# One panel of the queries' weights held for both tiles, a ring of 14 rows, and sums in the residual itself

## What was changed

The panel `("query", 0)` is loaded into a buffer of its own (`held`) in the first tile's turn of a layer and read from there in both; the three other query panels and all other panels are loaded per tile as before. The ring has 14 rows, and since 256 is no multiple of 14, the ring position of a beat now counts over all turns (`place`). VectorE's sums of v rows go into the residual `x` itself, and `acc` with its copy per turn is gone. The arrays `cand` and `one` of the routing share one buffer, and `fg` is 512 columns shorter.

```diff
-RING = 16
+RING = 14
...
-ACC_AT = 20
...
 def sums_done(turn, n):
-    return turn * (1 + SLOTS // 4) + 1 + n // 4 + 1
+    return turn * (SLOTS // 4) + n // 4 + 1
...
+def place(turn, beat):
+    return (turn * BEATS + beat) % RING
...
-W_ORDER = [(turn, *name) for turn in range(TURNS) for name in panels_of(turn)]
-W_N = {name: (n % 2, n // 2) for n, name in enumerate(W_ORDER)}
+HELD = ("query", 0)
+W_ORDER = [(turn, *name) for turn in range(TURNS) for name in panels_of(turn) if name != HELD or turn % TILES == 0]
+W_SLOTS = [name for name in W_ORDER if name[1:] != HELD]
+W_N = {name: (n % 2, n // 2) for n, name in enumerate(W_SLOTS)}
...
-        fg = sb("fg", [P, 9728])
+        fg = sb("fg", [P, 9216])
+        held = sb("held", [P, KT * PANEL])
         keep = sb("keep", [P, 3072])
-        acc = sb("acc", [P, D])
...
-        one_ = sb("one", [P, 2, TOPK, TOPK])
+        one_ = cand_
...
-            for n, name in enumerate(W_ORDER):
+            n = -1
+            for name in W_ORDER:
+                if name[1:] == HELD:
+                    if name[0]:
+                        ps, use = PP_N[(name[0] - 1, *HELD)]
+                        sp.wait_ge(pp_full[ps], use + 1)
+                    src = A["pk_w_q"][name[0] // TILES].rearrange("(k p) (n c) -> n p k c", p=P, c=PANEL)[HELD[1]]
+                    sp.dma_start(held[:, :].rearrange("p (k c) -> p k c", k=KT), src).then_inc(held_in, 16)
+                    continue
+                n += 1
                 slot, _ = W_N[name]
                 if n >= 2:
-                    before = W_ORDER[n - 2]
+                    before = W_SLOTS[n - 2]
...
-                    r = beat % RING
+                    r = place(turn, beat)
...
             def weight(name, kt=KT):
 
+                if name[1:] == HELD:
+                    pe.wait_ge(held_in, 16 * (name[0] // TILES) + 16)
+                    return held[:, :].rearrange("p (k c) -> p k c", k=kt)
...
-                if beat == ACC_AT:
-                    dve.tensor_copy(acc[:, :], x[:, t, :]).then_inc(vd_used, 1)
...
-                    dve.scalar_tensor_tensor(acc[:, :], ring[:, r, :], act_v[:, t, n:n + 1], acc[:, :],
+                    dve.scalar_tensor_tensor(x[:, t, :], ring[:, r, :], act_v[:, t, n:n + 1], x[:, t, :],
                                              ALU.mult, ALU.add).then_inc(vd_used, 1)
...
-                dve.tensor_tensor(x[:, t, :], VA[:, :], acc[:, :], ALU.add).then_inc(x_done, 1)
+                dve.tensor_tensor(x[:, t, :], VA[:, :], x[:, t, :], ALU.add).then_inc(x_done, 1)
```

More of the change, by code:

```diff
@@ L363, in trunk @@
         half_used = sem("half_used")
+        held_in = sem("held_in")
         pp_full = [sem(f"pp_full{s}") for s in range(2)]
@@ L561, in background @@
                 done = products_done(turn, n)
-                pe.wait_ge(land[beat % RING], landed(turn, beat))
+                pe.wait_ge(land[place(turn, beat)], landed(turn, beat))
                 pe.wait_ge(diag_ready, done)
@@ L565, in background @@
                     last = pe.matmul(VA[:, c * PANEL:(c + 1) * PANEL], diag[:, (done - 1) % DIAGS, :],
-                                     ring[:, beat % RING, c * PANEL:(c + 1) * PANEL], start=(n == 0),
+                                     ring[:, place(turn, beat), c * PANEL:(c + 1) * PANEL], start=(n == 0),
                                      stop=(n == SLOTS - 2), skip_group_check=True)
@@ L1144, in background @@
                     dve.wait_ge(w_ready, turn * HEADS + n // TOPK + 1)
-                    dve.wait_ge(vd_used, sums_done(turn, n) - 1)
-                    dve.scalar_tensor_tensor(acc[:, :], ring[:, r, :], act_v[:, t, n:n + 1], acc[:, :],
+                    if sums_done(turn, n) > 1:
+                        dve.wait_ge(vd_used, sums_done(turn, n) - 1)
+                    dve.scalar_tensor_tensor(x[:, t, :], ring[:, r, :], act_v[:, t, n:n + 1], x[:, t, :],
                                              ALU.mult, ALU.add).then_inc(vd_used, 1)
```

## The program it belongs to

```python
def _peer_ffn(h, w_q, sub_keys, u, v):
    ht = h.reshape(T, D)
    qh = (ht @ w_q).reshape(T, PK_HEADS, 2, PK_DQ // 2)          # w_q: 1024 x 2048
    s = jnp.einsum('thcd,hcnd->thcn', qh, sub_keys)
    s_a, i_a = lax.top_k(s[:, :, 0], PK_TOPK)
    s_b, i_b = lax.top_k(s[:, :, 1], PK_TOPK)
    ...
    top_s, sel = lax.top_k(cand_s, PK_TOPK)
    idx = jnp.take_along_axis(cand_i, sel, axis=-1)
    gate = jax.nn.softmax(top_s, axis=-1)
    # for each token and each of its 8 x 16 experts:
    act = jax.nn.gelu(jnp.einsum('td,thkd->thk', hb, u[ib]), approximate=False)
    return jnp.einsum('thk,thkd->td', gb * act, v[ib])

for layer in range(4):
    x = x + mixer[layer % 3](rmsnorm(x, mix_norm[layer]))
    x = x + _peer_ffn(rmsnorm(x, ffn_norm[layer]), ...)
```

## The kernel as it stood

| what | value |
|---|---|
| time, median of 3 runs | 3492.29 us (3491.3 to 3493.01) |
| the profiled execution's own time | 3498.42 us |
| its span in the trace | 3496.6 us |
| PE busy | 2706.8 us (77%) |
| VectorE (DVE) busy | 2411.3 us (69%) |
| GpSimd (POOL) busy | 2030.2 us (58%) |
| ScalarE (ACT) busy | 709.6 us (20%) |
| DMA moved | 1353.23 MB, mean 387 GB/s |
| gathers (software queue) | 1074.26 MB, 77.9% of 16 engines' span |
| SyncE's queue (weights) | 262.22 MB, 20.1% of 16 engines' span |

### Profiler output for the unedited kernel

How to read it: one execution, slowest core, us unless ns; L and a number is a source line. 1 busy time by engine, 2 the same in 40 slices (tenths; PEclk the granted TensorE clock), 3 DMA queues, 4 the chain that set the end, 5 groups by cost and what they waited for, 6 DMA issues and landing times.

```text
span 3496.6 us, 29457 instructions
## 1 busy us (share of the span) xinstructions
PE 2706.8 (77%) x9449; PEld 1481.4 (42%) x9449; DVE 2411.3 (69%) x5053; ACT 709.6 (20%) x1436; POOL 2030.2 (58%) x2062
## 2 busy tenths in 40 slices
PE   7668788687877787778887787877778787794668
PEld 5564345234533345443354433545335444451223
DVE  2489856886669776684566846567877688678764
ACT  2122222222122121111111111122222222121111
POOL 0054755557565574644556446564675637667776
PEclk9689989899898998989899999888999889997889
DMA  7299999999999999999999999999999999999999
GB/s 264 72 359 401 409 401 404 405 402 405 399 406 402 390 408 398 407 401 401 404 397 406 396 402 404 388 407 386 400 406 399 407 380 408 401 386 410 378 410 370
DMA packets 431095, 1353.23 MB, mean 387 GB/s; under 512 B 35376, under 2 KB 35616, under 8 KB 430944
## 3 DMA queue, kind: packets, MB, share of 16 engines
q0 software_dynamic: 295280, 1074.26, 77.9%
q1 hardware_dynamic: 129712, 262.22, 20.1%
q10 hardware_dynamic: 5952, 14.88, 1.2%
HBM read 1350.17 MB, written 1.05 MB: 386 GB/s over the span
## 4 chain that ended last, share of the span: by engine, by line
DMA 44%; PE 28%; DVE 13%; POOL 10%; issue 5%; ACT 1%; DVEq 0%; SPq 0%; POOLq 0%; PEldq 0%; ACTq 0%
DMA ring<-in_pk_v,idx 25%; PE VA L565 13%; POOL ring L544 10%; DMA ring<-in_pk_u,idx 9%; DMA wring<-in_hg_w_in 7%; PE PP L626 6%; DVE ring L1140 5%; PE PP L632 3%; PE PP L701 2%; DMA wring<-in_rt_w_out 1%; PE PP L809 1%; PE PP L658 1%; DMA wring<-in_rt_w_in 1%; DVE nidx L1411 1%; PE TP L601 1%
## 5 line engine op out<-in xcount | busy, mean ns | idle before, releaser
L565 PE MATMUL VA<-ring,diag 128*128 128x512 f32 x3072 | 1549.6, 648 | 482.0 <-DMA ring<-in_pk_v,idx 480.2
L1140 DVE CUSTOM_DVE_ANT_0 ring<-ring,HP 128x1024 f32<-128x1024 f32 x1024 | 1231.8, 1219 | 603.9 <-DMA ring<-in_pk_u,idx 589.3
L544 POOL DMA_INDIRECT ring<-in_pk_v,idx x1024 | 1017.4, 994 | 832.6 <-PE VA L565 475.6
L544 POOL DMA_INDIRECT ring<-in_pk_u,idx x1024 | 1007.0, 983 | 619.1 <-issue 258.6
L565 PEld LDWEIGHTS VA<-ring,diag 128*128 128x128 f32 x3072 | 590.2, 203 | 1288.9 <-DMA ring<-in_pk_v,idx 660.2
L626 PE MATMUL PP<-hT,wring 128*128 128x128 f32 x3584 | 452.9, 290 | 105.9 <-DMA wring<-in_hg_w_in 60.2
L626 PEld LDWEIGHTS PP<-hT,wring 128*128 128x128 f32 x3584 | 448.2, 207 | 140.3 <-DMA wring<-in_hg_w_in 55.4
L1146 DVE SCALAR_TENSOR_TENSOR acc<-ring,act_v,acc 128x1024 f32<-128x1024 f32 x256 | 328.8, 1284 | 258.8 <-DMA ring<-in_pk_v,idx 252.4
L876 ACT ACTIVATE diag<-ident,act_v 128x128 f32<-128x128 f32 x768 | 283.2, 395 | 1033.0 <-PE VA L565 820.8
L632 PE MATMUL PP<-wring,hT 128*128 128x512 f32 x800 | 373.4, 622 | 43.9 <-DMA wring<-in_hg_w_in 23.4
L632 PEld LDWEIGHTS PP<-wring,hT 128*128 128x128 f32 x800 | 158.8, 201 | 255.1 <-issue 196.5
(11 more groups left out here) (206 smaller groups left out, 1616.6 us busy)
## 6 DMA issues: line engine op xcount, KB each, us to landing
wring<-in_hg_w_in SPq DMA_DIRECT2D x32, 2048.0 KB, 19.5
wring<-in_pk_w_q SPq DMA_DIRECT2D x32, 2048.0 KB, 20.3
wring<-in_rt_w_in SPq DMA_DIRECT2D x24, 2048.0 KB, 20.4
wring<-in_at_w_in SPq DMA_DIRECT2D x18, 2048.0 KB, 20.2
wring<-in_hg_w_out SPq DMA_DIRECT2D x8, 2048.0 KB, 21.4
ring<-in_pk_u,idx POOLq DMA_INDIRECT x1024, 16.8
ring<-in_pk_v,idx POOLq DMA_INDIRECT x1024, 16.9
wring<-in_rt_w_out SPq DMA_DIRECT2D x8, 2048.0 KB, 19.7
```

What stands on the lines that cost most here:

```text
L544: pool.indirect_dma_start(ring[:, r, :], None, src, bass.IndirectOffsetOnAxis(ap=idx[:, turn % TILES, n:n + 1], axis=0), element_offset=tu ...
L565: last = pe.matmul(VA[:, c * PANEL:(c + 1) * PANEL], diag[:, (done - 1) % DIAGS, :], ring[:, beat % RING, c * PANEL:(c + 1) * PANEL], star ...
L1140: dve.tensor_tensor_reduce(ring[:, r, :], ring[:, r, :], HP[:, :], 1.0, 0.0, ALU.mult, ALU.add, act_v[:, t, n:n + 1]).then_inc(u_used, 1)
```

## Expected

The prediction took the kernel to be bound by its DMA engines once the gathers run. Its terms summed as 3492.3 - 21.0 (panel bytes) + 8 (shorter ring) = 3479 us, 0.4% faster, range 3468 to 3491 us.

## Measured

The kernel now needs 0.5% less time.

The changed kernel takes 3477.91 us (median of 5 runs, 3475.26 to 3480.67) against 3493.01 us before (5 runs): ratio 0.995, 95% interval 0.9937 to 0.9964. That is 15.1 us less by the medians, 0.5% or 17.5 us by the ratio (12.6 to 22.0 us), and faster beyond the noise.

A forecast was written before the change was run, and what follows sets the result against it.

The forecast's parts named there:

- What bounds the kernel: From the third slice on, DMA engines nine tenths or more busy at about 400 GB/s, in stretches whose work differs widely.
- The saving: Second tile's fetch of the first query panel: four transfers of 2048 KB, 8.39 MB, 21.0 us, nearly all on the path.
- The shorter ring: Two rows fewer in the gather ring: likely three stalls starving about 2.6 us earlier, 8 us added.
- The reason given for that term: Where consumers fall behind and traffic already drops, each stall should start starving the DMA about 2.6 us earlier.
- three holes: Windows where traffic drops, losing 1.9, 3.1 and 4.0 us against 405 GB/s; three such stalls taken as the likely number.
- Queueing: Most of a gathered row's about 17 us from issue to landing is queueing; a shorter queue costs nothing in saturated stretches.
- The prediction's way to a slower kernel: Stalls sixteen rows just bridge become holes: twelve at 2.6 us, 31 us, time 3502 us; slower by over 0.2%: 0.10.
- The copies: Eight copies into acc leave VectorE, which does not set the end: counted as nothing; shared routing buffer orders nothing anew.

## Looking back

### Why the prediction was right, and where a size was off

**What bounds the kernel.** It was read as bound by its DMA engines once the gathers run: 400 GB/s in slices of very different work. The runs bear it out. Putting the four transfers of 2048 KB back into the changed kernel, with all its buffers as they are, took it from 3477.91 to 3499.78 us. This is the main cause of the measured outcome: 8.39 MB fewer bytes over queues that are nearly always full from 200 us on, worth 21.9 us, of which the rest of the change gives back about 4.

**The saving.** 8.39 MB at 400 GB/s was put at 21.0 us. Measured with the panel's second fetch left out of the kernel before, its matmuls kept on other data and sixteen rows in the ring, it is 22.4 us (17.8 to 27.2), and with the panel put back into the changed kernel 21.9 us. Dividing bytes by the rate of a saturated stretch was enough, and no engine's wait had to be followed: PE stood idle 3.1 us in all before the matmuls on this panel, held or fetched again, and most or all of that was for ScalarE.

**The shorter ring.** The prediction took 8 us for two rows fewer. With a ring of 14 rows as the only change the kernel before took 3497.46 us, ratio 1.0008 (0.9999 to 1.0017), and with the whole change but the saved bytes 1.0012 (1.0003 to 1.0021), so 3 to 4 us, between nothing and 7.3. This is the term that was mis-sized, by about a factor of two. It moved the time little: the whole was put at 3479 us and measured at 3477.9 us. That these lie 1 us apart is in part luck: the forecast was 13.3 us less, and the ratio, 0.995, makes the gain 17.5 us (12.6 to 22.0), close to the 18.2 us that the measured terms give. That a shorter ring costs something is clear of noise only for four rows: the changed kernel with twelve took 3481.11 us, against 3470.63 us for the one with sixteen and the panel left out, 10.5 us more for the same bytes.

**The reason given for that term** did not hold as told. It said that each stall which already left the DMA idle would starve 2.6 us earlier. In the stage from 2400 to 2460 us two windows had lost 1.9 and 3.1 us before; with fourteen rows the same stage lost 0.9 us, though GpSimd waited just as long for PE (32.1 us against 31.4 us). By the traces it was the panel's leaving that closed this hole: with fourteen rows and the panel put back the three windows lost 5.5 us, as much as the 5.4 us of before, and with sixteen rows and the panel left out 1.7 us. The hole near 3100 us stayed at 4 us, and one of 2.9 us stands at 2240 us. The prediction also named three holes where the trace before has eight windows under 380 GB/s, 20.8 us in all; the changed kernel has ten, 22.6 us in all. Which stalls become holes changes with how panels and gathers fall together, and counting those of one trace does not give the price. Where the 3 to 4 us arise was not isolated.

**Queueing.** The prediction said that most of the time a row takes to land is queueing, so that a shorter queue costs nothing in saturated stretches. The first half held: medians of 16.9, 14.2 and 11.4 us with 16, 14 and 12 rows, while the mean rate stayed at 387 GB/s in each. That rounded rate cannot show a cost of a few us, as 4 us of the whole are 0.4 GB/s. Where gathers had the engines to themselves (3120 to 3140 us of the changed kernel) a row landed in 6.6 us with the DMA share still full, 1.03 at 412 GB/s: some five rows under way were enough there. Even the changed kernel with 12 rows took 3481.11 us, 3.2 us over the one with 14. The prediction's way to a slower kernel, twelve new holes at 2.6 us each, did not come about.

**Sharing.** The gathers and the panels are issued from GpSimd and SyncE but draw on one rate. In the changed kernel 16 gathers start in 20 us at 412 GB/s when no panel comes in (3120 to 3140 us), and 10 at 401 GB/s while SyncE's queue takes 40% of the engines (2400 to 2420 us). The Trainium skill, DMA: Bandwidth & Descriptors, section "Issuing engines are not separate DMA queues", says that transfers of the scalar, sync and gpsimd engines run on the same 16 DMA engines and interleave. The trace agrees with it: a panel saved on SyncE's queue came back as time for the gathers.

**The copies.** The eight copies into `acc` and the shared routing array were counted as nothing. VectorE's busy time fell by 6.5 us (2411.3 to 2404.8 us), of which the copies were 5.6 us. The changed kernel with the panel fetched again has this part of the change and the kernel before with only the shorter ring has not; both have fourteen rows and all bytes, and they stand at 1.0012 and 1.0008 of the time before with overlapping intervals: no effect of it was seen.

### What to carry to other kernels

When the DMA share is full in stretches whose engines do different things, price a change by its bytes over the saturated rate, and look for data fetched twice before looking at any engine. Buffer depth that mostly lengthens a queue is cheap room for data that is read again, here some 3 to 5 us per two rows against 21 us for the panel: compare the landing time at two depths, and if it falls by just the transfer time of the rows taken away, those rows were mostly queue. Do not price a shorter ring by the holes that one trace shows, since they move.

### What the runs showed of the hardware

The opening, before any gather, is not the same length in each execution. The first 200 us of the kernel before and then of the one with the ring of 14 alone, whose opening has the same work (busy by engine, clock, DMA share, GB/s):

```profile
0.00:200.00 200.00, 146.03 (x789) 115.85 (x790) 79.95 (x177) 40.72 (x55) 11.64 (x20) 0.86 0.52 178
```

```profile
0.00:200.00 200.00, 143.61 (x825) 113.51 (x825) 84.59 (x200) 41.92 (x58) 16.03 (x25) 0.90 0.55 190
```

With a mean granted clock of 0.90 in place of 0.86 the second started its first gather at 186.8 us, 5.8 us before the first at 192.6 us. The kernel with the panel left out had 0.90 as well and started at 186.7 us; that the clock is the cause was not tested. The runs of one kernel spread over about 9 us (3490.02 to 3498.85 us for the one before), so of two single executions a difference of 5 us says nothing.

Reads from HBM went on at 409 to 412 GB/s for whole windows of 20 us, as from 3120 to 3140 us of the changed kernel, where only gathers ran (412 GB/s). The Trainium skill, DMA: Bandwidth & Descriptors, section "Where 436 GB/s comes from", puts the ceiling of the ports at 435 GB/s and says that for transfers from HBM a limit of about 358 GB/s per core binds, half of what the two cores of a stack have together. Here, with one core running the kernel, the measurement lies 15% above that limit and decides.
